# Places in the engines' orders changed in the opening, the first steady tile and the tail of an encoder step

## The chip, the cores and the metric

The kernel is one program on all 8 cores of a Trainium2 chip, and no core talks to another. A time is the device time of one execution, in microseconds (us), of the slowest core. A comparison runs the kernel before beside the changed one on the same chip.

## What is computed

One layer of a streaming encoder over 2 sequences of 16384 rows of 1024 channels, and 8 short sequences of 64 rows with caches. Each row h goes through

```
u = rms_norm(h) @ w_in                       # 1024 -> 5376 columns
qA,kA,vA,zA, qB,kB,vB,zB, gA,gB = split(u)   # q and k of both mixers: rms_norm per head
oA = window attention (8 q heads, 2 kv heads, 2 chunks of 64 back + own, ALiBi, sinks)
oB = band attention   (8 heads, 8 chunks back + own, bias by clipped distance)
m  = sigmoid(gA)*((oA*silu(zA)) @ w_o_win) + sigmoid(gB)*((oB*silu(zB)) @ w_o_band)
h  = h + m @ w_out
y  = h + sigmoid(rms_norm(h) @ w_ple_gate) * (p @ w_ple)
```

The last normalised keys and values come out too. The short sequences see cached keys and values ahead of their own.

## The kernel before

Each core has 4096 prompt rows, 32 tiles of 128 rows, numbered 4 to 35; tiles 0 to 3 are the 512 rows before, of which only keys and values are needed. Tile 36 (`SM`) is the core's short sequence of 64 rows. Everything of one layer stays in SBUF. Every engine has an order written out by hand, and semaphores alone tie the engines together; an engine runs its own order strictly, so a step that waits holds all that stands behind it.

Three parts follow each other. The **opening** handles tiles 0 to 7 in a mixed order while the weights arrive; its second half is the stretch from `x_tr(7)` on, in which tiles 4, 5 and 6 get their last steps and tile 7 its projection. The **steady loop** runs t = 7 to 34: TensorE does attention of tile t, the input projection of n = t + 1 and the dense steps of t - 1 (and `ow` of t). The **tail** handles t = 35 and tile 36.

Steps of TensorE (`pe`, lines 254 to 937): `inproj(t, piece, lo, hi)` projects one piece of w_in (v, k, a, qb, qa, za, zb, g0 to g3) in 8 matmuls, of which lo to hi are issued; `q_tr`, `k_tr`, `a_tr`, `z_tr` transpose through PSUM; `scores(t, u)` forms the score block u of 7 (0 and 1 window, 2 to 6 band); `pv(t, mixer, half, [u])` multiplies with the values; `ow`, `ob`, `out`, `pg`, `ple` are the dense steps after attention. `s_pair`, `s_scores`, `s_pv` are the same for tile 36.

Steps of ScalarE (`act`): `xs(t)` squares and sums a tile of x from its f32 load; `sq` squares a piece for its norm; `e(t, u)` is the exponential of a score block; `tz`, `gate`, `tp` are tanh; `v_out`, `ka_out`, `kb_out`, `q_out`, `at` copy out of PSUM; `h_cast`, `h_sum` prepare the second norm. Steps of VectorE (`dve`): `xs` (a small step behind ScalarE's), `ss` sums squares per head, `norm` writes the normalised piece, `em` multiplies an exponential with its bias table, `on` normalises the attention output, `z`, `gow`, `gob`, `merge`, `x1`, `gpl`, `x2` are gates and residuals; `pg_gain` multiplies the eight blocks of W_pg with the norm's gain once, in the opening; `k_keep`, `a_keep`, `v_keep` write what goes out as cache. Steps of GpSimd (`pool`): `rx`, `rs`, `rh` are powers of -1/2, `gated` multiplies with the gate, `cut` zeroes a corner of an exponential, and the weight loads are issued here. SyncE (`sp`) issues, in order, the DMA transposes ("turns") of q, k, z, m and h in the steady loop, the stores of y and the loads of x.

PSUM has five banks for `psmm`, handed out first in, first out (`Banks`): a step takes the bank that was given back longest ago, and waits until that bank's former content has been read. So moving a step on TensorE also changes whose reader each later step waits for. The reader that frees a bank is named in `FREED`, for example:

```
"qa": lambda t: [(d_qan, nq(t))], "qb": lambda t: [(d_qbn, nq(t))],
```

that is, the bank of qa is free when `norm(t, "qa")` of VectorE has run. `d_x1` (of `x1`) frees the banks of `out`.

In the tail the cached keys are loaded by GpSimd (`skb` in four parts, `ska`) into the room of the weight pieces qb and qa, turned by SyncE, and multiplied by a gain on ScalarE (`a_ska`, `a_skb`) before `s_scores(0)` and `s_scores(2)` read them. SyncE waits for all five loads at once (`ld_ck, 16 * 5`), and the z turns of tile 35, on which `ow(35)` rests, stand behind the five turns.

## Time and profile before

| | |
|---|---|
| runs | 1208.39, 1211.44, 1212.24 us; median 1211.44 |
| the profiled execution | 1207.16 us, span 1205.6 us |
| spans of the eight cores | 1203.0 to 1205.6 us, granted clock 0.996 to 0.997 |
| VectorE, ScalarE, GpSimd busy | 60%, 53%, 39% of the span |
| TensorE by 40 slices of 30 us | first slice 4 tenths, last two 7 tenths, all others 8 or 9 or more |

The page divides the span into 40 slices; a digit is the busy share in tenths. A stop of TensorE is seen in its timeline as the bracket behind a group: how long the engine stood idle ahead of it, and which instruction's end let it go on. The instructions before the arrow of a tile's name are the writers, those after it the readers' inputs: `actT<-mbuf` writes actT from mbuf.

### The profile page before, as it was taken

What the parts mean: (1) busy time and instruction counts of PE and PEld (TensorE: products, weight loads), DVE (VectorE), ACT (ScalarE), POOL (GpSimd) and SP (SyncE); (2) the same over time, 40 slices, a digit from 0 to 9 for tenths busy, and PEclk for the clock granted to TensorE, in tenths of its full rate; (3) what the DMA queues carried; (4) which work ended last, traced back from release to release, by engine and by line L of the source; (5) the groups of instructions that cost most, each with busy time, mean ns of one, the idle gap of its engine ahead of it and who ended that gap; (6) DMA issues with size and microseconds to landing.
All of it is one profiled execution on the core that took longest, in us unless ns stands there. A gap on an engine that the chain in (4) does not pass through costs nothing.

```text
span 1205.6 us, 24081 instructions; the slowest of 8 cores (1203.0 to 1205.6 us)
## 1 busy us (share of the span) xinstructions
PE 1156.1 (96%) x8216; PEld 562.9 (47%) x8216; DVE 728.7 (60%) x1491; ACT 636.3 (53%) x983; POOL 472.3 (39%) x518
## 2 busy tenths in 40 slices
PE   4989899999999999999999999999999999999977
PEld 2544444444444444444444444444444444444433
DVE  3665635656665556666655566566655566666655
ACT  3674435555455555555455555554455555554542
POOL 4732214344433344344433443344333444444350
PEclk9999999999999999999999999999999999999999
DMA  9999252333333333333333322333333333433382
GB/s 191 199 180 169 45 109 52 66 81 87 74 82 83 79 79 66 67 83 83 78 78 87 78 66 62 81 86 79 79 82 83 74 70 81 100 85 94 100 120 75
DMA packets 177894, 108.82 MB, mean 90 GB/s; under 512 B 155824, under 2 KB 161072, under 8 KB 175696
## 3 DMA queue, kind: packets, MB, share of 16 engines
q1 hardware_dynamic: 159520, 73.17, 24.4%
q0 software_dynamic: 18256, 34.12, 17.5%
q8 instruction: 69, 1.13, 0.4%
q14 instruction: 49, 0.40, 0.1%
HBM read 80.83 MB, written 21.50 MB: 85 GB/s over the span
## 4 chain that ended last, share of the span: by engine, by line
PE 88%; DMA 3%; DVE 2%; issue 2%; POOL 2%; ACT 1%; SPq 1%; ACTq 0%; DVEq 0%; POOLq 0%
PE psmm L322 48%; PE psmm L467 26%; PE pso L446 4%; PE pss L414 4%; PE psmm L484 2%; PE pss L405 2%; POOL st L1807 1%; DMA W_in<-w_in 1%; SPq L1995 1%; DMA y<-xb 1%; DMA xb<-xm 1%; DMA W_in<-ckw 1%; PE psmm L901 0%; ACT ET L1039 0%; PE psmm L826 0%
## 5 line engine op out<-in xcount | busy, mean ns | idle before, releaser
L322 PE MATMUL psmm<-W_in,xT 128*128 128x512 bf16 (+1 forms) x2776 | 640.1, 371 | 2.2 <-DVE qkn L1346 0.9
L322 PEld LDWEIGHTS psmm<-W_in,xT 128*128 128x128 bf16 x2776 | 243.2, 98 | 246.0 <-issue 15.3
L1039 ACT ACTIVATE ET<-pss 128x1024 bf16<-128x1024 f32 x213 | 217.2, 1020 | 156.1 <-PE pss L414 132.3
L1807 POOL TENSOR_TENSOR st<-st,mhalf 128x8 f32<-128x8 f32 (+1 forms) x137 | 192.5, 1411 | 40.3 <-DVE st L1325 37.3
L1057 ACT ACTIVATE tg<-psmm,st 128x512 bf16<-128x512 f32 x128 | 87.9, 687 | 189.4 <-PE psmm L322 189.3
L1818 POOL TENSOR_TENSOR zs<-ont,zs 128x256 bf16<-128x256 f32 x126 | 83.8, 666 | 193.2 <-DVE ont L1421 193.1
L1395 DVE TENSOR_TENSOR ET<-ET,tabAs 128x1024 bf16<-128x1024 bf16 x64 | 44.1, 689 | 130.9 <-ACT ET L1039 130.9
L467 PE MATMUL psmm<-W_pg,actT 128*128 128x512 bf16 x512 | 116.1, 379 | 4.9 <-DMA actT<-mbuf 2.4
L467 PE MATMUL psmm<-W_out,actT 128*128 128x512 bf16 x512 | 116.6, 379 | 0.4
L1483 DVE SCALAR_TENSOR_TENSOR psmm<-t1t,psmm 128x512 f32<-128x512 f32 x64 | 41.7, 692 | 99.9 <-PE psmm L484 99.9
L982 ACT ACTIVATE scr<-psmm 128x512 f32<-128x512 f32 (+1 forms) x137 | 70.8, 517 | 52.2 <-PE psmm L322 51.9
L1798 POOL TENSOR_TENSOR st<-st,mhalf 128x2 f32<-128x2 f32 x37 | 37.6, 1017 | 137.4 <-DVE st L1310 137.3
L1074 ACT ACTIVATE t1t<-psmm,stq 128x512 f32<-128x512 f32 x64 | 43.7, 686 | 85.1 <-PE psmm L467 85.1
L1321 DVE TENSOR_REDUCE st<-scr 128x8 f32<-128x512 f32 (+1 forms) x137 | 79.6, 581 | 12.9 <-ACT scr L982 12.8
L1395 DVE TENSOR_TENSOR ET<-ET,tabBs 128x1024 bf16<-128x1024 bf16 x64 | 46.5, 727 | 67.2 <-ACT ET L1039 66.1
L467 PEld LDWEIGHTS psmm<-W_pg,actT 128*128 128x128 bf16 x512 | 49.7, 98 | 64.9 <-issue 5.0
L446 PEld LDWEIGHTS pso<-vb,ET 128*128 128x128 bf16 x1280 | 60.4, 98 | 41.3 <-issue 5.2
L467 PEld LDWEIGHTS psmm<-W_out,actT 128*128 128x128 bf16 x512 | 49.1, 98 | 61.1 <-DVE qkn L1346 7.5
L414 PE MATMUL pss<-qbT,kbT 64*128 64x128 bf16 x1280 | 63.8, 219 | 5.4 <-ACT ET L1039 4.7
L446 PE MATMUL pso<-vb,ET 128*128 128x65 bf16 x1280 | 65.3, 194 | 2.9 <-DVE ont L1421 2.3
L1325 DVE TENSOR_SCALAR st<-st 128x8 f32<-128x8 f32 (+1 forms) x137 | 64.0, 467 | 4.9
L1443 DVE SCALAR_TENSOR_TENSOR t1t<-tg,psmm 128x512 f32<-128x512 bf16 x64 | 43.8, 687 | 36.6 <-PE psmm L467 36.6
(211 smaller groups left out, 1350.4 us busy)
## 6 DMA issues: line engine op xcount, KB each, us to landing
y<-xb SPq DMA_DIRECT2D x32, 512.0 KB, 2.9
xb<-xm SPq DMA_DIRECT2D x29, 512.0 KB, 3.6
W_in<-w_in POOLq DMA_DIRECT2D x9, 1024.0 KB, 32.6
xT<-xmT POOLq DMA_DIRECT2D x28, 256.0 KB, 3.8
W_out<-xh POOLq DMA_DIRECT2D x4, 512.0 KB, 8.9
pT<-pmT POOLq DMA_DIRECT2D x32, 64.0 KB, 2.4
W_out<-w_out POOLq DMA_DIRECT2D x2, 1024.0 KB, 41.4
W_pg<-w_pg POOLq DMA_DIRECT2D x2, 1024.0 KB, 33.3
```

What stands on the lines that cost most here:

```text
L322: i = pe.matmul(bank[:, 0:w], xa[:, c * 128:(c + 1) * 128], W_in[ri][:, c, :], start=(c == 0), stop=(c == 7))
L414: i = pe.matmul(ps_s[:, hh * 512 + hq * 128:hh * 512 + (hq + 1) * 128], kbT[rows, slot_b(kt), cs], qbT[par][rows, cs], start=True, stop=True)
L446: i = pe.matmul(ps_o[:, hq * 65:(hq + 1) * 65], E[:, hh * 512 + hq * 128:hh * 512 + (hq + 1) * 128], v_ap, start=(u == first and hq == 0), ...
L467: i = pe.matmul(bank[:], actT[:, (k0 + c) * 128:(k0 + c + 1) * 128], Wt[:, c, nb * 512:(nb + 1) * 512], start=(c == 0), stop=(c == kc - 1))
L982: act.activation(out=buf[:, 0:w], in_=ps_mm[bank_of[nm, t]][:, 0:w], func=AF.Square)._wait_ge(mm[nm], n_(t)).then_inc(done, 1)
L1039: act.activation(out=E[:], in_=ps_s[:], func=AF.Exp)._wait_ge(m_sc, g).then_inc(a_e, 1)
L1057: act.activation(out=tg[t % 2][:, i * 512:(i + 1) * 512], in_=ps_mm[bank_of[f"g{i}", t]][:], func=AF.Tanh, scale=rxh_of(t))._wait_ge(mm["g ...
L1321: dve.tensor_reduce(out=a_, in_=v3(scr[scr_of[nm, t]][:, 0:64 * nh], 64), axis=AX.X, op=ALU.add)._wait_ge(sqd, n_(t)).then_inc(d_rd, 1)
L1325: dve.tensor_scalar(out=a_, in0=a_, scalar1=st[:, st_of(t) + 55:st_of(t) + 56], scalar2=None, op0=ALU.add)._wait_ge(d_rd, rd_n[0]).then_in ...
L1395: dve.tensor_tensor(out=E[:], in0=E[:], in1=tab[:, rel * 1024:(rel + 1) * 1024], op=ALU.mult)._wait_ge(a_e, nsc(t, u)).then_inc(d_em, 1)
L1807: pool.tensor_tensor(out=st[:, o + 26 + c:o + 26 + c + nh], in0=st[:, o + c:o + c + nh], in1=mhalf[:, 0:nh], op=ALU.pow)._wait_ge(rdy, n_( ...
L1818: pool.tensor_tensor(out=z_ap, in0=on3, in1=z_ap, op=ALU.mult)._wait_ge(d_on, npv(t, j)).then_inc(p_zs, 1)
```

## The change

Orders alone are changed, and two semaphores. In the opening's second half steps of TensorE, ScalarE, VectorE and GpSimd change places. For tile 7 alone, `xs(8)` moves behind `e(7,1)` and `e(7,2)` on ScalarE and behind `em(7,1)` and `on(7,0)` on VectorE, and `rx(8)` behind `cut(7)` on GpSimd. In the tail, `pg(34)` and the second half of tile 36's z projection go behind other steps, the loads of the cached keys start in two pairs, and the gain of `skbT` moves from ScalarE to VectorE. The two loads of W_pg, one semaphore before, get one each, and `pg_gain` waits only for the half that it reads. The arithmetic is the same.

```diff
-    ld_ow, ld_ob, ld_out, ld_pg, ld_pl = sem("ld_ow"), sem("ld_ob"), sem("ld_out"), sem("ld_pg"), sem("ld_pl")
+    ld_ow, ld_ob, ld_out, ld_pl = sem("ld_ow"), sem("ld_ob"), sem("ld_out"), sem("ld_pl")
+    ld_pg = [sem(f"ld_pg{i}") for i in range(2)]
...
 TensorE, opening
             inproj(7, "a")
+            q_k_there(6, 2); scores(6, 2)
+            inproj(7, "qb", 0, 4)
             out(4)
-            q_k_there(6, 2); scores(6, 2)
             pv(6, "A", 0, [1])
-            inproj(7, "qb")
+            inproj(7, "qb", 4, 8)
...
             pv(6, "B", 0, [4])
+            q_k_there(6, 6); scores(6, 6)
+            inproj(6, "g0", 0, 4)
             z_tr(3, ("th", 4, 0), mbuf, 0, (a_hc, 1))
             z_tr(3, ("th", 4, 1), mbuf, 1, (d_hc, 1))
-            q_k_there(6, 6); scores(6, 6)
-            inproj(6, "g0", 0, 4)
...
             k_tr(7)
+            inproj(6, "g1")
+            pv(6, "B", 0, [6])
             pg(4)
-            pv(6, "B", 0, [6])
             ple(4)
...
+            inproj(6, "g2", 0, 4)
             ow(5); ob(5)
+            inproj(6, "g2", 4, 8)
             pv(6, "B", 1, [2, 3, 4, 5, 6])
-            inproj(6, "g1")
+            inproj(6, "g3")
...
-            inproj(6, "g2")
+            inproj(7, "za")
             out(5)
-            inproj(6, "g3"); inproj(7, "za")
+            inproj(7, "zb")
...
-            inproj(7, "zb")
+            inproj(7, "g0", 0, 4)
             pg(5); ple(5)
-            inproj(7, "g0"); inproj(7, "g1")
+            inproj(7, "g0", 4, 8)
+            inproj(7, "g1")
 TensorE, tail
-            s_pair(("z", SM), ("za", "zb"), 4, 8, mm["z"])
             q_tr(SM, "qb"); q_tr(SM, "qa")
             pv(t, "B", 0, [5])
+            k_tr(SM); a_tr(SM)
+            pv(t, "B", 0, [6])
+            s_pair(("z", SM), ("za", "zb"), 4, 8, mm["z"])
+            pv(t, "B", 1, [2, 3, 4, 5, 6])
             pg(t - 1)
-            pv(t, "B", 0, [6])
-            pv(t, "B", 1, [2, 3, 4, 5, 6])
             ple(t - 1)
-            k_tr(SM); a_tr(SM)
 ScalarE, opening: v_out(7) ahead of at(3); gate(6,1) ahead of tp(4); gate(6,2), gate(6,3) ahead of at(5);
 tz(7,0) ahead of h_cast(5); tz(7,1) ahead of at(6)
 ScalarE, tile 7
                 e(t, 0)
-                xs(n)
+                if t > 7:
+                    xs(n)
                 e(t, 1)
+                if t == 7:
+                    e(t, 2)
+                    xs(n)
                 sq(n, "qa"); sq(n, "a")
-                e(t, 2)
+                if t > 7:
+                    e(t, 2)
 ScalarE, tail
+            kb_out(SM); ka_out(SM)
+            act.mul(skaT, skaT, gcol[:, 0:1])._wait_ge(tr_ska, 16).then_inc(a_ska, 1)
             buf = take(("za", SM), (d_z, nz(SM, 0)))
...
-            act.mul(skaT, skaT, gcol[:, 0:1])._wait_ge(tr_ska, 16).then_inc(a_ska, 1)
             tp(t - 1, 0); tp(t - 1, 1)
-            kb_out(SM); ka_out(SM)
-            act.mul(skbT, skbT, gcol[:, 2:3])._wait_ge(tr_sk, 16 * 4).then_inc(a_skb, 1)
 VectorE, opening
                 for c in range(c0, c1):
...
-                                      op0=ALU.mult)._wait_ge(ld_pg, 32).then_inc(d_pg, 1)
+                                      op0=ALU.mult)._wait_ge(ld_pg[c // 4], 16).then_inc(d_pg, 1)
...
             z(6, 1)
+            em(6, 0)
             ss(7, "qa")
-            em(6, 0)
+            at(2, ("tm", 4, 1), 4, (mm["ob"], n2(4, 1)))
             norm(7, "qa")
             em(6, 1)
-            at(2, ("tm", 4, 1), 4, (mm["ob"], n2(4, 1)))
             ss(7, "a")
             on(6, 0)
             norm(7, "a")
+            on(6, 1)
             x1(4, 0); x1(4, 1)
             h_cast(4)
             ss(7, "qb")
-            on(6, 1)
+            ss(7, "k")
+            pg_gain(0, 2)
             norm(7, "qb")
-            ss(7, "k")
+            pg_gain(2, 4)
             norm(7, "k")
             h_sum(4)
             em(6, 2)
             at(3, ("th", 4, 1), 6, (mm["out"], n2(4, 1)))
-            pg_gain(0, 6)
             em(6, 3)
-            pg_gain(6, 8)
+            pg_gain(4, 8)
...
+            z(7, 0)
             h_cast(5)
             h_sum(5)
-            z(7, 0)
 VectorE, tile 7
-                xs(n)
+                if t > 7:
+                    xs(n)
                 em(t, 1)
+                if t == 7:
+                    on(t, 0)
+                    xs(n)
                 ss(n, "qa"); ss(n, "a")
-                on(t, 0)
+                if t > 7:
+                    on(t, 0)
 VectorE, tail: norm(SM,"a"), a_keep ahead of h_sum(34); v_keep ahead of em(35,3); on(35,2) ahead of the z step;
 on(35,3) ahead of gpl(34)
+            dve.tensor_scalar(out=skbT, in0=skbT, scalar1=gcol[:, 2:3], scalar2=None, op0=ALU.mult)._wait_ge(
+                tr_sk, 16 * 4).then_inc(d_skb, 1)
             s_em(0)
 GpSimd
-            rows(W_pg, w_pg, 0, 4, ld_pg)
+            rows(W_pg, w_pg, 0, 4, ld_pg[0])
             gated(5, 0)
-            rows(W_pg, w_pg, 4, 8, ld_pg)
+            rows(W_pg, w_pg, 4, 8, ld_pg[1])
...
+            rs(7, "k")
             gated(6, 1)
-            rs(7, "k")
 tile 7: rx(8) behind cut(7); tail:
             rs(SM, "qb")
-            gated(t, 1)
+            pool.wait_ge(mm["qb"], nq(SM))
...
+            ck_load(0); ck_load(1)
             rs(SM, "qa")
             rs(SM, "k")
-            pool.wait_ge(mm["qb"], nq(SM))
-            for i in range(4):
-                pool.dma_start(out=skb[:, i * 512:(i + 1) * 512], in_=ckb[i * 128:(i + 1) * 128, :]).then_inc(ld_ck, 16)
+            ck_load(2); ck_load(3)
+            gated(t, 1)
+            rs(SM, "a")
             pool.wait_ge(mm["qa"], nq(SM))
             pool.dma_start(out=ska, in_=ckw[:, :]).then_inc(ld_ck, 16)
...
-            rs(SM, "a")
```

## Rows read from the trace of the kernel before

**Rows 1.** The page, busy time of TensorE: us, share of the span, instructions.
```profile
PE 1156.1 (96%) x8216; PEld 562.9 (47%) x8216; DVE 728.7 (60%) x1491; ACT 636.3 (53%) x983; POOL 472.3 (39%) x518
```
**Rows 2.** Windows of 3 us: length, TensorE busy, granted clock, DMA share, GB/s.
```profile
183.00:186.00 3.00, 3.00 (x18) 0.50 0.00 0
...
1155.00:1158.00 3.00, 0.86 (x4) 1.00 1.74 163
```
**Rows 3.** Timeline of TensorE, opening: start, length, group, idle before and its releaser.
```profile
112.57 0.62 PE L379 MATMUL psmm<-identb,mbuf 128*128 128x128 bf16 x8
114.67 0.28 PE L446 MATMUL pso<-va,ET 128*128 128x65 bf16 x4 [1.48 <-DVE ET L1395]
...
136.25 3.61 PE L467 MATMUL psmm<-W_pg,actT 128*128 128x512 bf16 x16 [1.86 <-DVE W_pg L1494]
...
172.23 0.39 PE L405 MATMUL pss<-qaT,kaT 64*128 64x512 bf16 x2
```
**Rows 4.** Timeline of VectorE, opening and tile 34.
```profile
116.06 0.69 DVE L1346 TENSOR_TENSOR qkn<-psmm,st 128x512 bf16<-128x512 f32 x1 [1.53 <-POOL st L1807]
...
132.04 2.46 DVE L1494 TENSOR_SCALAR W_pg<-W_pg,cons_s 128x1024 bf16<-128x1024 bf16 x6
...
1117.46 1.59 DVE L1395 TENSOR_TENSOR ET<-ET,tabBs 128x1024 bf16<-128x1024 bf16 x1 [0.24 <-ACT ET L1039]
```
**Rows 5.** Timeline of GpSimd, opening and tile 34.
```profile
114.02 2.01 POOL L1807 TENSOR_TENSOR st<-st,mhalf 128x8 f32<-128x8 f32 x1 [9.41 <-DVE st L1325]
...
125.36 1.64 POOL L1807 TENSOR_TENSOR st<-st,mhalf 128x8 f32<-128x8 f32 x1 [2.29 <-DVE st L1325]
...
1117.24 1.27 POOL L1834 TENSOR_TENSOR tg<-tg,cons_s 128x512 f32<-128x512 f32 x1 [1.40 <-DVE tg L1362]
```
**Rows 6.** The tile W_pg: issues of its two loads, and their time to landing.
```profile
L1771 POOL DMA_DIRECT2D W_pg<-w_pg x2: 582/586/591, 90.5 to 91.7; - x2
...
DMA to landing us min/median/max: 30.7/33.3/35.9
```
**Rows 7.** Timeline of TensorE, tiles 7 and 8.
```profile
182.31 0.40 PE L414 MATMUL pss<-qbT,kbT 64*128 64x128 bf16 x8 [4.28 <-ACT ET L1039]
...
188.05 3.62 PE L467 MATMUL psmm<-W_out,actT 128*128 128x512 bf16 x16
...
212.26 0.39 PE L405 MATMUL pss<-qaT,kaT 64*128 64x512 bf16 x2
...
218.00 0.40 PE L414 MATMUL pss<-qbT,kbT 64*128 64x128 bf16 x8
...
222.16 3.62 PE L467 MATMUL psmm<-W_out,actT 128*128 128x512 bf16 x16
```
**Rows 8.** Timelines of SyncE's queue and of ScalarE, opening's end and tile 7.
```profile
162.95 1.32 SPq L1995 DMA_TRANSPOSE actT<-zs  x1
...
173.90 0.34 SPq L2036 DMA_DIRECT2D xb<-xm  x1
...
180.19 1.06 ACT L972 ACTIVATE scr<-xb 128x1024 bf16<-128x1024 f32 x1 [6.26 <-DMA xb<-xm]
```
**Rows 9.** Timelines of GpSimd, SyncE's queue and TensorE, tail.
```profile
1149.10 2.23 POOL L1962 DMA_DIRECT2D W_in<-ckb  x4
1151.29 0.57 POOL L1964 DMA_DIRECT2D W_in<-ckw  x1
...
1157.54 7.41 SPq L1995 DMA_TRANSPOSE W_in<-W_in  x5
...
1165.77 2.60 SPq L1995 DMA_TRANSPOSE actT<-zs  x2
...
1168.69 0.28 PE L779 MATMUL pss<-qaT,kaT 64*128 64x256 bf16 x2 [2.94 <-ACT ET L1232]
1169.58 3.31 PE L467 MATMUL psmm<-W_ow,actT 128*128 128x512 bf16 x8 [0.61 <-DMA actT<-zs]
```
**Rows 10.** The page, DMA issues: size, median us from issue to landing.
```profile
pT<-pmT POOLq DMA_DIRECT2D x32, 64.0 KB, 2.4
```

More of the change, by code:

```diff
@@ L452, in _ @@
             DENSE = {"ow": (W_ow, 0, 4, ld_ow, 16, d_ow), "ob": (W_ob, 4, 4, ld_ob, 16, d_ob),
-                     "out": (W_out, 0, 8, ld_out, 32, d_x1), "pg": (W_pg, 0, 8, ld_pg, 32, a_tp)}
+                     "out": (W_out, 0, 8, ld_out, 32, d_x1), "pg": (W_pg, 0, 8, ld_pg[0], 16, a_tp)}
             def dense(t, nm, nb, lo, hi, *ready):
@@ L1188, in _ @@
             kb_out(7)
+            gate(6, 1)
             tp(4, 0); tp(4, 1)
             at(4, ("tz", 5, 0), 7, (mm["pg"], n2(4, 1)))
-            gate(6, 1)
+            gate(6, 2)
+            gate(6, 3)
             at(5, ("tm", 5, 0), 9, (mm["ow"], n2(5, 1)))
-            gate(6, 2)
+            tz(7, 0)
             h_cast(5)
             h_sum(5)
-            gate(6, 3)
-            tz(7, 0)
+            tz(7, 1)
             at(6, ("th", 5, 0), 11, (mm["out"], n2(5, 1)))
-            tz(7, 1)
             tp(5, 0); tp(5, 1)
@@ L1698, in _ @@
             ss(SM, "a")
+            norm(SM, "a"); a_keep(SM)
             h_sum(t - 1)
             em(t, 2)
-            norm(SM, "a"); a_keep(SM)
+            v_keep(SM)
             em(t, 3)
-            v_keep(SM)
+            on(t, 2)
             dve.wait_ge(tr_lo, 16 * ntr(SM - 2, 0))
@@ L1931, in _ @@
                 xT_load(t + 2) if t + 2 <= SM else None
-                rx(n)
+                if t > 7:
+                    rx(n)
                 cut(t)
+                if t == 7:
+                    rx(n)
                 rs(n, "qa")
@@ L1956, in _, with ck_load @@
             rs(SM, "qb")
-            gated(t, 1)
+            pool.wait_ge(mm["qb"], nq(SM))
+            def ck_load(i):
+                pool.dma_start(out=skb[:, i * 512:(i + 1) * 512], in_=ckb[i * 128:(i + 1) * 128, :]).then_inc(ld_ck, 16)
+            ck_load(0); ck_load(1)
             rs(SM, "qa")
             rs(SM, "k")
-            pool.wait_ge(mm["qb"], nq(SM))
-            for i in range(4):
-                pool.dma_start(out=skb[:, i * 512:(i + 1) * 512], in_=ckb[i * 128:(i + 1) * 128, :]).then_inc(ld_ck, 16)
+            ck_load(2); ck_load(3)
+            gated(t, 1)
+            rs(SM, "a")
             pool.wait_ge(mm["qa"], nq(SM))
```

9 lines of the change are left out of this document (4 added, 5 removed).

## Prediction

> **What bounds the kernel now.** I read four views, in this order. The page's busy times: the TensorE stream is 96% of the span [rows 1], and in the steady tiles it has no idle time, so only stretches where TensorE stands still can be won. The windows of 3 us with the granted clock: after TensorE stood still it is 0.50 of full speed at 183 us, its lower level, while the stop within 1155 to 1158 us left it at 1.00 [rows 2]. The timeline of TensorE names each stop and who ended it: five small ones between 113 and 142 us (the first and the fourth stand in [rows 3]), one of 4.28 us in steady tile 7 [rows 7], two in the tail [rows 9]. The timelines of the other engines then say what each stop waited for and what else that engine has queued. The three regions of the diff are just these three.
>
> The profiled execution took 1207.16 us (span 1205.6), the median of the runs is 1211.44, 0.35% above it. The sum is made in the profiled execution's time and the gain is then taken from the median.
>
> **Opening's second half, old cost.** From the end of the eight transposes (issued from 112.57 us, 0.45 us) at 113.02 to the start of tile 7's scores at 172.23 us lie 59.2 us [rows 3]. The matmuls in it, counted in the issue distances that the same rows show (0.87 us for four of 512 columns, 0.33 us for one scores group, 3.45 us for a dense step of 16), come to about 50.0 us. So 9.2 us are waits. Named are 1.48, 1.41, 1.50, 1.86 and 0.54 us, 6.8 us in all; some 2.4 us are crumbs, the half microsecond by which out(4) waits inside for the VectorE copy at(2) the largest.
>
> **Opening, new order, step by step.** em(6,0) now comes ahead of ss(7,"qa"), so pv(6,"A",0,[0]) no longer waits 1.48 us. What is late next is a bank: counting the five-bank queue through both orders, out(4)'s first bank now comes from qa(7) (before: zb(6)), and that is free only when norm(7,"qa") ends, at 116.06 + 0.69 [rows 4]. TensorE would reach out(4) at 113.02 + 0.13 + 0.87 + 0.33 + 0.87 = 115.2 us, so it waits about 1.4 us there. The queries' power on GpSimd sets that time (2.01 us, otherwise 1.64 [rows 5]). Behind it out(4) runs unbroken, because the VectorE copy at(2) is now done before. The waits on on(6,0), on(6,1) and norm(7,"a") go, since x1(4), ss and norm stand behind on(6,1). The scores of u = 4 to 6 now find ScalarE in h_cast, sq(7,"k") and h_sum between the exponentials: about 0.3, 0.6 and 0.3 us. The z transposes and pv(5) wait some 0.25 us each for norm(7,"k") and em(6,2).
>
> The gain of W_pg: its two loads were issued at 90.5 and 91.7 us and landed after 30.7 and 35.9 us [rows 6], so at 121.2 and 127.6 us. The split semaphore lets the first four gains run from about 126 us, in the shadow of the powers. The last four run at about 132 us, 1.64 us for four by the six that took 2.46 us [rows 4]. With g1(6) moved ahead, pg(4) is reached at about 133.3 us with the gains just done: the 1.86 us go. The ScalarE copy's 0.54 us before ow(5) go behind half of g2(6). New there: ow(5)'s second bank waits for x2(4,1), 0.3 us, and pg(5) for the ScalarE copy, 0.15 us. The sum of new waits is 3.5 us, and I leave 0.8 us for crumbs.
>
> The moved gains have a price of their own. The trace shows VectorE and GpSimd holding each other: an em of VectorE took 1.59 us, and the first 1.05 us of it lie beside a GpSimd multiply that was running when it began [rows 4, 5]. pg_gain(0,2) and (2,4) now fall beside rs(7,"qb") and rs(7,"k"), and norm(7,"qb") and norm(7,"k") stand behind them with less than 1 us of slack. From nothing (each hidden) to the two powers' 2 x 1.64 us (each gain waits one out); I take 0.8 us. Waits after: 3.5 + 0.8 + 0.8 = 5.1 us. The opening gains 9.2 - 5.1 = 4.1 us, bounds 1.5 and 6.5.
>
> On this the Trainium skill's page "SBUF — State Buffer" (Who interferes with whom) speaks against the change: a VectorE instruction in a two-port mode, tensor_scalar among them, and a GpSimd instruction shut each other out for their whole length. The 1.59 us agree with it. By that rule alone the opening would gain 2.5 us less than by my 0.8 us.
>
> **Tile 7.** TensorE stops 4.28 us before scores(7,2), because e(7,1) stands behind xs(8) on ScalarE and xs(8) waits for the x load, which lands at 180.19 us [rows 7, 8]. The clock then falls. From 182.31 to out(6) at 188.05 us are 5.74 us, where tile 8 needs 4.16 us (218.00 to 222.16) [rows 7], so the fall costs 1.6 us: 5.9 us in all. The change puts xs(8) behind e(7,1) and e(7,2), and on VectorE behind em(7,1) and on(7,0). The stop goes, but the load is no earlier. It hangs on pg(5) through SyncE's queue: z_turn(6,0) at 162.95, x_load(8) at 173.90, landing 180.19 [rows 8], 17.4 us after pg(5)'s end at 162.8. What is late next is norm(8,"qa"), which frees the bank of out(6)'s second half; its shortest chain is xs 1.2, sq 0.6, ss 0.9, power 1.64 and norm 0.7 us, so 5.0 us after the landing, or 22.4 us after pg(5). TensorE reaches that bank 0.86 + 0.86 + 1.73 + 1.73 + 3.45 us of matmuls after pg(5) (ple, half of g0, g1, ow, g2 and g3), and then 9.9 + 0.9 us into the tile (tile 8: 212.26 to 222.16 [rows 7]): 19.4 us. So a stop of about 3.0 us stands in place of 4.28. e(7,3) is late too, but its first reader is beyond that stop.
>
> Does the clock fall again? It fell after 4.28 us; it did not in the stop of some 2 us before pg(34) [rows 2]. 3.0 us is nearer to the second, so I take no fall: tile 7 gains 5.9 - 3.0 = 2.9 us, with a fall 1.3 us.
>
> The Trainium skill's page "TensorE: Matmul & The Clock Gate" (What's actually happening) puts it the other way about: half rate is the default and activity releases it. By that rule a stop of 3.0 us may bring the half rate back, which makes it the second rival.
>
> **Tail.** The chain before is SyncE's. GpSimd issues the four cached-key loads behind rs(36,"k") at 1149.10 and ska at 1151.29; five turns start at 1157.54 when all have landed; z_turn(35,0) at 1165.77 stands behind them; ow(35) starts at 1169.58 when it lands [rows 9]. So ow(35) comes 12.0 us after the last cached load. The change issues two of the four at 1144.3, behind rs(36,"qb"), and the other two still at 1149.1. ska slips behind gated(35,1) and rs(36,"a"), to about 1152.4. It landed 6.2 us after its issue with four loads ahead, when the first turn starts [rows 9]; with two of them done long before I take 3.5 us, between that and the 2.4 us of the small pT loads [rows 10], the nearer end being the latter: 1155.9. The two ends give 1154.8 and 1158.6. ow(35) comes at 1167.9, a gain of 1.6 us, bounds -1.1 and 2.8.
>
> The rest lies beside it. pg(34) still waits for the h transposes (landed 1157.1). The z tanh now waits for ska's turn, at about 1158.5, and frees g0's bank at 1160.3, just ahead of TensorE. The skb gain goes from ScalarE to VectorE (about 0.9 us by two W_pg gains of half its width) and off the way of s_e(0), so the 2.94 us before s_scores(1) go [rows 9]; but TensorE then only arrives sooner at ow(35) and waits there some 4.5 us. The clock is likely to fall as before: the eight matmuls of ow took 3.31 us where eight take 1.73 [rows 9]. If that cover were gone nothing else would be earlier than 1163.4 us.
>
> **Sum.** 4.1 + 2.9 + 1.6 = 8.6 us: 1207.2 becomes 1198.6, and the median 1211.4 becomes 1202.8 us. A difference under 0.3% (3.6 us) can't be told from none.
>
> **Rivals.** Times are against the median.
> - The clock falls again in tile 7, or the load lands later than 17.4 us after pg(5): tile 7 gains 1.3 us, 1204.4 us. For it: the clock fell twice after stops of this order; against: the stop before pg(34) left it alone. Chance 0.20.
> - The tail gives nothing, because ska, now issued last and later, lands no sooner: 1204.4 us. For it: its new place; against: half the bytes are out of its way. 0.12.
> - More than forecast: the opening's new waits are mostly hidden (+2.4), or the stop before ow(35) is short enough for the clock to stay (+1.6): about 1199 us. 0.18.
> - VectorE and GpSimd hold each other up fully at the moved gains: 2.5 us less, 1205.3 us; with new bank waits as well the opening gains nothing, 1207 us. 0.11.
> - Slower: VectorE runs in order, and pg_gain(0,2) now stands ahead of norm(7,"qb"), norm(7,"k") and em(6,2). If W_pg's first half lands after 126 us, every microsecond of lateness holds TensorE one for one. It decides from 8.6 us beyond that slack, a landing at about 135 us where this trace has 121.2; a landing at 139 us gives 1215.5 us. 0.03.
>
> The forecast has the rest, 0.36. Faster: 0.36 + 0.20 + 0.12 + 0.18 and half of the 0.11, less 0.03 for chance between runs, gives 0.89. Slower 0.03, same 0.08. The range reaches from 1197 us (opening 6.5, tile 7 2.9, tail 2.8 and its clock) to 1208 us (opening 1.5, tile 7 1.3, tail 0.5).
>
> **What would show it.** In the profile after: no stop before pv(6,"A",0,[0]), one of about 1.4 us before out(4) put down to norm(7,"qa"); no stop before pg(4); tile 7's scores starting near 168 us. In tile 7 one stop inside out(6) put down to norm(8,"qa"), about 3 us, and the granted clock at 1.00 behind it. In the tail the first turn near 1155.9 less the 7.0 us gained before it, and ow still put down to the z transposes. I am wrong in the mechanism if tile 7 stops elsewhere, or if the opening's waits for exponentials exceed 2 us.

## Result, and the profile after

The changed kernel took 1201.24 us (median; 1200.17 to 1202.65), the kernel before 1210.83 us beside it on the same chip: ratio 0.9922, 95% interval 0.9908 to 0.9935. The forecast was 1202.8 us. Executions in which the cores of one die run at a lower granted clock, which every one of these kernels can have, are left out of the medians and ratios here. The profiled execution took 1201.66 us with a span of 1200.1 us on core 2, 5.5 us less than before; the other seven cores ended at 1192.0 to 1199.1 us.

The time is that of the slowest core, so I measured four distances on every core, from the timeline of TensorE. The last column is from the first scores of tile 35 (the last one) to the end.

```
median of the 8 cores, us     h transposes of  tile 7  tiles 8-34  tile 35 to end
                              tile 4 to tile 7
before                        59.7             39.4    921.7       70.8
after                         55.7             35.7    921.7       70.1
core 0 before (the slowest)   59.66            40.03   921.70      71.64
core 2 after  (the slowest)   55.28            35.98   921.70      71.95
```

The steady loop's median is the same to 0.1 us. The slowest core gained 4.38 in the opening and 4.05 us in tile 7, lost 0.31 in the tail, and started its transposes 2.62 us later than core 0 did before (115.19 against 112.57; between 111 and 115 us on the cores of either kernel): together the 5.5 us.

**Opening.** The timeline of TensorE after, core 2; the first line answers to the first of [rows 3]:

```profile
115.19 0.62 PE L380 MATMUL psmm<-identb,mbuf 128*128 128x128 bf16 x8
115.65 0.28 PE L447 MATMUL pso<-va,ET 128*128 128x65 bf16 x4
...
119.06 3.63 PE L468 MATMUL psmm<-W_out,actT 128*128 128x512 bf16 x16 [0.95 <-DVE qkn L1356]
...
128.33 0.40 PE L415 MATMUL pss<-qbT,kbT 64*128 64x128 bf16 x8 [0.50 <-ACT ET L1045]
...
132.09 0.61 PE L380 MATMUL psmm<-identb,mbuf 128*128 128x128 bf16 x8 [0.44 <-DVE qkn L1362]
...
136.69 3.61 PE L468 MATMUL psmm<-W_pg,actT 128*128 128x512 bf16 x16 [0.42 <-DVE W_pg L1504]
...
170.47 0.39 PE L406 MATMUL pss<-qaT,kaT 64*128 64x512 bf16 x2
```

No wait stands before pv any more, one of 0.95 us stands before out(4), put down to the norm of qa as forecast, and pg(4) waits 0.42 instead of 1.86 us. From the transposes' end (115.19 + 0.45) to 170.47 are 54.8 us, less the 50.0 us of matmuls 4.8 us of waits, where I had 5.1. The waits that the timeline names in it are 0.95, 0.50, 0.44, 0.42 and 0.24 us, 2.55 us in all; the other 2.3 us, by the same count of the matmuls, are crumbs, idle times too short for the timeline to name. Timelines of VectorE and GpSimd after, core 2 [rows 4, 5]:

```profile
118.31 0.69 DVE L1356 TENSOR_TENSOR qkn<-psmm,st 128x512 bf16<-128x512 f32 x1 [1.42 <-POOL st L1825]
...
128.56 0.88 DVE L1504 TENSOR_SCALAR W_pg<-W_pg,cons_s 128x1024 bf16<-128x1024 bf16 x2
...
130.15 0.87 DVE L1504 TENSOR_SCALAR W_pg<-W_pg,cons_s 128x1024 bf16<-128x1024 bf16 x2
...
116.64 1.64 POOL L1825 TENSOR_TENSOR st<-st,mhalf 128x8 f32<-128x8 f32 x1 [9.41 <-DVE st L1335]
...
127.87 3.24 POOL L1825 TENSOR_TENSOR st<-st,mhalf 128x8 f32<-128x8 f32 x2 [3.39 <-DVE st L1335]
```

The power ahead of the norm took 1.64, not 2.01 us. The moved gains lie wholly inside the two powers (127.87 to 131.11), and neither engine was held there: 0.44 us a gain, 1.62 us a power.

**Tile 7.** Timelines of TensorE, SyncE's queue, ScalarE and VectorE after, core 2 [rows 7, 8]:

```profile
176.20 0.40 PE L415 MATMUL pss<-qbT,kbT 64*128 64x128 bf16 x8
...
183.09 2.76 PE L468 MATMUL psmm<-W_out,actT 128*128 128x512 bf16 x12 [1.70 <-DVE qkn L1356]
...
172.17 0.33 SPq L2060 DMA_DIRECT2D xb<-xm  x1
...
176.64 1.11 ACT L1042 ACTIVATE ET<-pss,cons_s 128x1024 bf16<-128x1024 f32 x1 [1.58 <-PE pss L415]
177.97 1.06 ACT L978 ACTIVATE scr<-xb 128x1024 bf16<-128x1024 f32 x1 [0.21 <-DMA xb<-xm]
...
182.34 0.69 DVE L1356 TENSOR_TENSOR qkn<-psmm,st 128x512 bf16<-128x512 f32 x1
```

The stop before scores(7,2) (4.28 us) is gone; one of 1.70 us has come inside out(6), four matmuls in, put down to norm(8,"qa"). On core 2 the granted clock stayed at its upper level; core 4 had a stop of 2.81 us there, and its clock fell. Windows of 3 us behind the stop (columns as in [rows 2], with those of the other engines between), core 2 and then core 4, and the TensorE line of core 4:

```profile
183.00:186.00 3.00, 2.91 (x20) 1.47 (x20) 2.55 (x9) 0.00 (x0) 3.00 (x4) 1.00 0.28 59
...
182.00:185.00 3.00, 2.95 (x8) 1.08 (x9) 2.43 (x7) 0.00 (x0) 3.00 (x4) 0.59 0.29 59
```
```profile
182.05 4.45 PE L468 MATMUL psmm<-W_out,actT 128*128 128x512 bf16 x12 [2.81 <-DVE qkn L1356]
```

**Tail.** Timelines of GpSimd, SyncE's queue and TensorE after, core 2 [rows 9]:

```profile
1138.40 1.17 POOL L1980 DMA_DIRECT2D W_in<-ckb  x2
...
1143.35 1.20 POOL L1980 DMA_DIRECT2D W_in<-ckb  x2
...
1146.85 0.62 POOL L1989 DMA_DIRECT2D W_in<-ckw  x1
...
1158.61 0.94 POOL L1995 DMA_DIRECT2D W_in<-cvb  x1
...
1149.69 8.45 SPq L2019 DMA_TRANSPOSE W_in<-W_in  x5
...
1158.97 2.61 SPq L2019 DMA_TRANSPOSE actT<-zs  x2
...
1163.85 3.57 PE L468 MATMUL psmm<-W_ow,actT 128*128 128x512 bf16 x8 [4.16 <-DMA actT<-zs]
```

ska landed 2.8 us after its issue, and the first turn comes 21.5 us after tile 35's first scores, before 23.6. But the five turns took 8.45 us instead of 7.41, and z's turn landed 4.88 us after its issue instead of 3.81: each gives back one of the two microseconds won. Core 3 of the same execution, SyncE's queue, GpSimd and TensorE:

```profile
1154.72 2.56 SPq L2019 DMA_TRANSPOSE actT<-zs  x2
...
1155.20 0.94 POOL L1995 DMA_DIRECT2D W_in<-cvb  x1
...
1157.42 1.89 PE L468 MATMUL psmm<-W_ow,actT 128*128 128x512 bf16 x8 [1.16 <-DMA actT<-zs]
```

There z landed after 2.70 us and the eight matmuls of ow took 1.89 us and not 3.57, 32.1 us after tile 35's first scores instead of 35.7. Cores 3, 4, 6 and 7 have ow at 31.6 to 32.6 us, cores 0, 1, 2 and 5 at 34.8 to 35.8; before, all eight were at 33.9 to 36.3 us. In what follows "ow's start" is this distance.

### The profile page after: what moved, and what is told of

It is laid out like the page before. It is cut to its first block, busy times and chain, and to the rows that moved or that the text cites. A ratio compares the mean times of both kernels' runs of the same rounds, so it can differ in the third digit from the quotient of the medians.

```text
span 1200.1 us, 24081 instructions; the slowest of 8 cores (1192.0 to 1200.1 us)
## 1 busy us (share of the span) xinstructions
PE 1156.6 (96%) x8216; PEld 563.2 (47%) x8216; DVE 729.0 (61%) x1492; ACT 635.3 (53%) x982; POOL 473.7 (39%) x518
## 4 chain that ended last, share of the span: by engine, by line
PE 88%; DVE 3%; DMA 3%; POOL 2%; issue 2%; ACT 1%; SPq 1%; ACTq 0%; DVEq 0%; POOLq 0%
PE psmm L323 48%; PE psmm L468 26%; PE pso L447 4%; PE pss L415 4%; PE psmm L485 2%; PE pss L406 2%; POOL st L1825 1%; DMA W_in<-w_in 1%; SPq L2019 1%; DMA y<-xb 1%; DMA xb<-xm 0%; PE psmm L907 0%; ACT ET L1045 0%; DMA actT<-zs 0%; DVE xb L1480 0%
## 5 line engine op out<-in xcount | busy, mean ns | idle before, releaser
L1825 POOL TENSOR_TENSOR st<-st,mhalf 128x8 f32<-128x8 f32 (+1 forms) x137 | 192.5, 1411 | 41.7 <-DVE st L1335 38.8
L468 PE MATMUL psmm<-W_ow,actT 128*128 128x512 bf16 x256 | 62.3, 387 | 4.4 <-DMA actT<-zs 4.2
## 6 DMA issues: line engine op xcount, KB each, us to landing
W_pg<-w_pg POOLq DMA_DIRECT2D x2, 1024.0 KB, 31.5
```

The costliest lines, as they stand in the source:

```text
L468: i = pe.matmul(bank[:], actT[:, (k0 + c) * 128:(k0 + c + 1) * 128], Wt[:, c, nb * 512:(nb + 1) * 512], start=(c == 0), stop=(c == kc - 1))
L1825: pool.tensor_tensor(out=st[:, o + 26 + c:o + 26 + c + nh], in0=st[:, o + c:o + c + nh], in1=mhalf[:, 0:nh], op=ALU.pow)._wait_ge(rdy, n_( ...
```

## Experiments

**Each part alone.** e1 has the opening's edits and the two semaphores of W_pg, e2 those of tile 7, e3 those of the tail, the rest is as before; their lines stand in the diff of the change. For e2, for example, against the kernel before:

```diff
                 e(t, 0)
-                xs(n)
+                if t > 7:
+                    xs(n)
                 e(t, 1)
+                if t == 7:
+                    e(t, 2)
+                    xs(n)
```

> Only the opening's moves and the split W_pg semaphore are put into the kernel before; tile 7 and the tail keep the old orders. Theory (three separate gains that add up): from the z transposes at about 112 us to tile 7's scores 55.3 to 55.7 us instead of 59.6, and tile 7 as before or longer, about 40 us, since the x load hangs on pg(5), which now lies 0.86 us nearer to tile 7. So 3.5 to 4.4 us less than before, about 1206.8 against 1210.8. Rival (one gain that only moves the stop): tile 7's stop grows by most of what the opening won, tile 7 takes 43 us or more, and the time is within 1.5 us of before.

> Only xs(8) and rx(8) are moved for tile 7. Theory: the stop before scores(7,2) goes, with the clock's fall behind it, and a shorter one stands inside out(6), put down to norm(8,qa): 1.4 us if ScalarE's order sets it (xs behind e(7,2)), since the load then lands before e(7,2) is done. Tile 7 takes 35.6 to 36 us instead of 39 to 40.4, so 3.5 to 4 us less. Rival (my recorded sum): the stop inside out(6) is about 3 us or more, set by the landing of the load, tile 7 takes 37.2 us and the gain is 2.9 us or, with a fall of the clock, 1.3 us.

> Only the tail's moves. Theory: the first turn of the cached keys starts 2 us sooner on every core (21.4 us after tile 35's first scores instead of 23.6), but ow(35) comes sooner only where the last cached value load is issued behind the z turn of tile 35: there 31.6 to 32.6 us after tile 35's scores, elsewhere about 35 us as before. As the slowest core counts, 0 to 2 us less than before. Rival (my recorded sum): 1.6 us on every core, with little spread between the cores.

```
                 us       ratio to before [95%]      opening     tile 7        ow's start
e1_open_only     1205.21  0.9957 [0.9936, 0.9979]   55.3-57.3   38.7-42.5     33.9-35.7
e2_tile7_only    1207.55  0.9971 [0.9958, 0.9984]   59.7-63.8   35.7-38.8     34.5-36.7
e3_tail_only     1210.04  0.9983 [0.997, 0.9997]    59.7-64.6   38.0-41.7     31.5-35.4
```

The first column is a median; the kernel before has 1211.38 us beside these three. The three parts give 0.43, 0.29 and 0.17%, together 0.89% where the whole gives 0.78%: within the intervals they add up. Each shortens its own distance only. The long openings of e2 and e3 are no work of their edits: seven and six of the eight cores stop before out(4) for the load of W_out, for 0.5 to 2.9 us, and the 2.9 us are on core 4 of e3, which takes 64.6 us. In e1 the stop of 3.2 to 4.9 us before scores(7,2) is as it was, with the clock down behind it (on core 2 four matmuls of 512 columns took 1.89 us, otherwise 1.04); in e2, where the opening's waits stand, tile 7 still gets its 35.7 us on the cores where the load is in time. In e3 ow comes latest, at 35.4 us, on core 0, the only one whose last load of cached values is issued ahead of z's turn.

The runs e4 to e7, e10 and e11 were made once each. What is read from them are distances on their eight cores; their times alone tell little.

**The cached keys earlier.** All five loads stand ahead of `rs(36,"qa")`, the power of tile 36's window queries.

```diff
             rx(SM)
+            pool.wait_ge(mm["qb"], nq(SM))
+            ck_load(0)
             cut(t)
+            ck_load(1)
             gated(t, 0)
             rs(SM, "qb")
-            pool.wait_ge(mm["qb"], nq(SM))
-            ck_load(0); ck_load(1)
+            ck_load(2); ck_load(3)
+            pool.wait_ge(mm["qa"], nq(SM))
+            pool.dma_start(out=ska, in_=ckw[:, :]).then_inc(ld_ck, 16)
             rs(SM, "qa")
             rs(SM, "k")
-            ck_load(2); ck_load(3)
             gated(t, 1)
             rs(SM, "a")
-            pool.wait_ge(mm["qa"], nq(SM))
-            pool.dma_start(out=ska, in_=ckw[:, :]).then_inc(ld_ck, 16)
```

> The changed kernel, and in the tail GpSimd issues all five loads of cached keys into its idle places ahead of rs(36,qa): one behind rx(36), one behind cut(35), two and ska behind rs(36,qb). Theory (SyncE's queue of the five turns ahead of the z turn is what ow(35) waits for): the first turn starts 19.0 to 19.3 us after tile 35's first scores, straight behind the h turns, instead of 21.2 to 21.5; the z turn then waits for pg(34) alone; ow(35) comes 30.5 to 31.6 us after tile 35's scores on every core, where the changed kernel has 31.6 to 35.8, its eight matmuls take 1.9 us and ow to the end 34.6 us. Rival (the z turn is slowed by what shares the DMA engines, whenever it starts): the turns start sooner, but ow(35) still lies near 35 us on several cores and the clock falls there.

It took 1196.93 us in a single run, the kernel before 1208.84. Core 2, SyncE's queue and TensorE:

```profile
1147.22 6.49 SPq L2020 DMA_TRANSPOSE W_in<-W_in  x5
...
1155.21 2.61 SPq L2020 DMA_TRANSPOSE actT<-zs  x2
...
1160.04 1.89 PE L468 MATMUL psmm<-W_ow,actT 128*128 128x512 bf16 x8 [1.83 <-DMA actT<-zs]
```

The first turn comes at 19.2 us on all cores (before 22.9 to 24.1, changed kernel 21.2 to 21.5), z's turn is issued at 27.2 to 27.9, ow starts at 31.0 to 32.4 us on all eight and takes 1.89 us on all. So in the changed kernel the loads' place still set ow, as the prediction read it; only its gain was taken back. Here too z needs 3.3 to 5.2 us to land, though the nearest loads of cached values are issued 3.2 to 3.9 us ahead of its turn and 2.4 to 4.7 us behind.

**y, x and the square of tile 7's rows earlier.** SyncE stores y(4) and loads x(7) ahead of z_turn(6,0), and xs(8) goes ahead of e(7,2).

```diff
                 if t == 7:
-                    e(t, 2)
                     xs(n)
+                    e(t, 2)
...
-            z_turn(6, 0)
             y_store(4); x_load(7)
+            z_turn(6, 0)
```

> The changed kernel, and SyncE stores y of tile 4 and loads x(7) ahead of the z turns of tile 6, so that x(8) is asked for 3 us sooner; and xs(8) goes to ScalarE between e(7,1) and e(7,2). Theory (the stop inside out(6) is set by xs standing behind e(7,2), then by the chain xs, ss, power, norm): x(8) lands 12.5 to 13.5 us after pg(5) instead of 15 to 17, the stop shrinks from 1.38 to about 0.6 us and tile 7 takes about 34.9 us instead of 35.7. Rival (the load's landing is what counts and cannot be had sooner, because the store of y(5) holds it): landing 15 us or more, e(7,2) late, and a stop of 1.5 us or more before scores(7,3) in its place.

1198.98 us in a single run. Tile 7 takes 35.5 us on all eight cores with a stop of 1.20 us, where the changed kernel has 35.7 to 38.8. The spread goes, since no core waits for the x load; the stop is twice what I expected (0.6). Core 3, ScalarE, VectorE, TensorE:

```profile
173.01 1.05 ACT L978 ACTIVATE scr<-xb 128x1024 bf16<-128x1024 f32 x1
...
177.71 0.37 ACT L1003 ACTIVATE va<-psmm,st 128x128 bf16<-128x128 f32 x1 [1.24 <-POOL st L1816]
177.97 0.59 ACT L988 ACTIVATE scr<-psmm 128x512 f32<-128x512 f32 x1
...
178.59 0.69 DVE L1331 TENSOR_REDUCE st<-scr 128x8 f32<-128x512 f32 x1 [0.53 <-ACT scr L988]
...
179.91 0.68 DVE L1356 TENSOR_TENSOR qkn<-psmm,st 128x512 bf16<-128x512 f32 x1
...
180.65 2.76 PE L468 MATMUL psmm<-W_out,actT 128*128 128x512 bf16 x12 [1.20 <-DVE qkn L1356]
```

The square is done at 174.1, but norm(8,"qa") stands on VectorE behind ss(8,"qb"), that waits for ScalarE's sq(8,"qb"), and that stands behind va_out(8), which waits 1.24 us for a power of GpSimd. Moving one of these was not tried.

**W_pg's two loads under one wait.** The gains wait for both, in the changed order.

```diff
-    op0=ALU.mult)._wait_ge(ld_pg[c // 4], 16).then_inc(d_pg, 1)
+    op0=ALU.mult)._wait_ge(ld_pg[0], 32).then_inc(d_pg, 1)
...
-    rows(W_pg, w_pg, 4, 8, ld_pg[1])
+    rows(W_pg, w_pg, 4, 8, ld_pg[0])
```

> The changed kernel with one semaphore for both loads of W_pg again; the places of the gains stay. Theory (the split is not needed, since the first gains run 1 us after the second load has landed): from the z transposes to tile 7's scores 55.3 to 55.7 us as in the changed kernel, the first gains unmoved. Rival (recorded: the split lets the first four run early): the first gains start later by up to 1.5 us, norm(7,qb) and norm(7,k) behind them, and the stretch takes 56.5 us or more.

1204.43 us in a single run. The first gains now wait for the load on every core, 0.9 to 3.8 us; norm(7,"qb") and norm(7,"k") stand behind them, and the opening takes 56.5 to 60.2 us instead of 55.3 to 57.1. Core 4, VectorE, TensorE and a window:

```profile
129.72 0.88 DVE L1504 TENSOR_SCALAR W_pg<-W_pg,cons_s 128x1024 bf16<-128x1024 bf16 x2 [3.77 <-DMA W_pg<-w_pg]
...
131.25 1.04 PE L323 MATMUL psmm<-W_in,xT 128*128 128x512 bf16 x4 [3.28 <-DVE qkn L1362]
```
```profile
134.00:137.00 3.00, 3.00 (x18) 1.55 (x16) 2.31 (x6) 2.21 (x5) 0.00 (x0) 0.64 0.00 0
```

The split semaphore carries part of the gain, and this is the path of the rival "slower": VectorE waits 3.77 us for a late load, and TensorE 3.28 us behind it. After these 3.28 us of standing still the clock fell here too.

The same run shows what the moved gains cost beside another partner. On cores 0, 1, 5, 6 and 7 a pair of them now lies beside a GpSimd product (`gated`), where the changed kernel has it beside a power, and takes 1.15 to 1.30 us instead of 0.88; on three of these cores the product grows too, from 0.67 to 0.8 or 0.9 us. Core 6, VectorE, GpSimd:

```profile
127.92 1.29 DVE L1504 TENSOR_SCALAR W_pg<-W_pg,cons_s 128x1024 bf16<-128x1024 bf16 x2 [2.31 <-DMA W_pg<-w_pg]
...
128.04 0.89 POOL L1836 TENSOR_TENSOR zs<-ont,zs 128x256 bf16<-128x256 f32 x1
```

**out(4) as early as before.** The half of qb(7) goes behind it again.

```diff
             q_k_there(6, 2); scores(6, 2)
-            inproj(7, "qb", 0, 4)
             out(4)
+            inproj(7, "qb", 0, 4)
```

> The changed kernel, with out(4) ahead of the first half of inproj(7,qb) again. Theory (the stop before out(4) is the bank of qa(7), freed by norm(7,qa), because qb(7) took the bank ahead): out(4) starts at once in the bank of zb(6) and stops inside, before its second half's bank, for about 1.8 us less the 0.87 us it does meanwhile; the sum of the stops in that place stays within 0.5 us of 0.95 and the stretch at 55.3 to 56.3 us. Rival (something else holds out(4), the ScalarE copy of the m transposes): the stop stands ahead of out(4) as before.

1207.58 us in a single run. Core 1, then core 4, TensorE:

```profile
115.53 1.02 PE L468 MATMUL psmm<-W_out,actT 128*128 128x512 bf16 x4
117.48 2.76 PE L468 MATMUL psmm<-W_out,actT 128*128 128x512 bf16 x12 [0.92 <-DVE qkn L1356]
```
```profile
117.63 6.09 PE L468 MATMUL psmm<-W_out,actT 128*128 128x512 bf16 x16 [3.73 <-DMA W_out<-w_out]
```

On core 1 the same wait for norm(7,"qa") stands four matmuls into out(4), and the opening takes 55.3 us: the bank sets the time, wherever out(4) stands. On cores 0, 2, 4 and 6 W_out has not landed when out(4) comes: they stop for 2.9 to 4.1 us and take 58.8 to 61.0 us, core 4 with the clock down (6.09 us for 16 matmuls, otherwise 3.63). So the half of qb(7) ahead of out(4) buys nothing against the bank, but 2.5 to 3.9 us against a weight that is late. That is by cores on which W_out lets out(4) go equally late: 4.84 us after the transposes' start the opening takes 58.8 us here and 56.2 in e10 (4.85), at 5.68 us 61.0 here and 57.1 in the changed kernel (5.73). I had not seen this, since I read core 0 of the trace of before; cores 2, 4 and 6 of the same trace stop for W_out for 1.09, 0.74 and 0.88 us. Core 2 of before, TensorE:

```profile
116.22 3.61 PE L467 MATMUL psmm<-W_out,actT 128*128 128x512 bf16 x15 [1.09 <-DMA W_out<-w_out]
```

**What stretches z's turn.** In the changed kernel's execution and its repetition below, ow's delay behind the issue of z's turn goes with the issue of the last load of cached values on GpSimd:

```
last value load issued, us after z's turn     cores   z's issue to ow, us
-0.66 to -0.06                                6       4.5 to 6.0
+0.33, +0.34                                  2       4.2, 4.4
+0.48 to +1.12                                5       2.66 to 2.83
+2.18 to +2.27                                3       3.2 to 3.35
```

Two edits of the changed kernel tell whether the load is the cause:

```diff
 e10_last_values_late
+            pool.wait_ge(mm["ow"], n2(t, 0))
             cv_load(3)
 e11_last_values_early
+            cv_load(3)
             gated(t, 2)
             gated(t, 3)
-            cv_load(3)
```

> The changed kernel with one wait more on GpSimd: the last load of cached values is issued only when ow's first half is done, so no small packets of this core stand beside the transpose of z. Theory that this load stretches z's transpose: it lands within 3.5 us of its issue on all cores, ow starts 31.5 to 32.8 us after the last tile's first scores everywhere, and is 1.9 to 2.4 us long. Theory that ow comes late because the cached keys' transposes end late: nothing moves, four or so cores stay at 34.8 to 35.8 us. The sum against the accumulated cached values comes later then, and may cost some us behind ow; only the way to ow is read.

> The changed kernel with the last load of cached values issued two GpSimd multiplies earlier, some 4 us. Theory that its packets stretch z's transpose when they run beside it: they are through before it on most cores, and ow starts at 31.5 to 33 us on most. Theory that the keys' transposes set it: the load now runs beside these, they grow by 0.5 us or more and ow stays late on as many cores as before or more.

e10 took 1199.71 us in a single run, and on all eight cores ow starts 2.60 to 2.75 us after the issue of z's turn, which is little more than the 2.6 us that the queue spends on the two of them. Core 0, SyncE's queue, TensorE, GpSimd:

```profile
1156.79 2.59 SPq L2020 DMA_TRANSPOSE actT<-zs  x2
...
1159.40 1.89 PE L468 MATMUL psmm<-W_ow,actT 128*128 128x512 bf16 x8 [1.04 <-DMA actT<-zs]
...
1161.23 0.94 POOL L1995 DMA_DIRECT2D W_in<-cvb  x1 [3.89 <-PE psmm L468]
```

The load was the cause of that part, the length of z's landing in the changed kernel. Nothing is lost behind ow (34.5 to 35.3 us to the end on seven cores). ow's start is 31.8 to 34.0 us, not below 32.8 everywhere: on three cores the keys' turns themselves ended late (they took 7.9 to 8.5 us), and what lengthens these is open. e11 (1202.82 us, a single run) tells little: the load was issued at 29.6 to 31.5 us as before, since GpSimd stood for 3.7 to 5.6 us ahead of it (a wait that the profile gives to nothing on seven cores), and two gate products now stood behind it.

**Both edits together, and the changed kernel again.** e8 has the edits of e4 and e5.

> The changed kernel with both edits that the last looks spoke for: the cached-key loads in front of the powers of the tail (as in e4_keys_early), and y's store, its load and the square of the tile's rows put ahead (as in e5_y_first). Theory that the gains lie in separate stretches: tile 7 takes 35.5 us on all eight cores, the way from the last tile's first scores to ow 31 to 32.5 us with ow at 1.89 us, ow to the end 34.6 us; the slowest core, now held by its late ow, comes 4 to 6 us under the changed kernel of the same chip, 1195 to 1197 us, ratio to it 0.995 to 0.997. Rival, that what is won ahead is lost in the shared memory since all eight cores then transpose at the same moment: turns over 9 us, and no more than 1 us under the changed kernel.

> The changed kernel itself once more, beside the one with both edits on the same chip. Both theories: 1200 to 1203 us, and a split of ow's start over the cores into about 32 and about 35 us after the last tile's first scores. If the split follows the chip's cores (0, 1, 2 and 5 late) it is a matter of place; if it falls on other cores, of the moment.

```
                    median us   ratio to before [95%]      slowest core, profiled
e8_both             1196.17     0.9885 [0.9866, 0.9904]    1193.4
e9_changed_again    1204.02     0.994  [0.9918, 0.9963]    1203.1
```

Both edits take 0.55% off the changed kernel (0.9885 / 0.994). Tile 7 is 35.5 us and ow 1.89 us on every core, and the spans lie within 3.4 us, where e9's lie within 10. e9 came out above the expected 1203: on five of its cores tile 7 took 38.4 to 39.6 us, with stops of 2.4 to 2.8 us. Late were the ow of cores 0, 4, 5 and 7 this time, so being late is not tied to particular cores.

**How long a stop brings the clock down.** The stop inside out(6) stands on all cores of the changed kernel and in the experiments that move xs(8), with different lengths. Up to 2.1 us the twelve matmuls behind it always took 2.76 us, as at the upper clock; from 2.12 to 2.85 us they did so on some cores and took 4.0 us or more on others; the two longer stops (3.18 us in e4, 3.35 in e10) brought the clock down. The ends of the mixed range are core 6 of e10, granted clock 0.51 behind the stop, and core 1 of e4, 1.00. TensorE of either:

```profile
180.54 4.43 PE L468 MATMUL psmm<-W_out,actT 128*128 128x512 bf16 x12 [2.12 <-DVE qkn L1356]
```
```profile
182.70 2.76 PE L468 MATMUL psmm<-W_out,actT 128*128 128x512 bf16 x12 [2.85 <-DVE qkn L1356]
```

**All value loads late.** e12 adds to e8 that the last three wait for z's turn to land.

```diff
-            cv_load(1)
             k_gain(SM)
-            cv_load(2)
             a_gain(SM)
             gated(t, 2)
             gated(t, 3)
+            pool.wait_ge(tr_lo, 16 * ntr(t, 0))
+            cv_load(1)
+            cv_load(2)
             cv_load(3)
```

> The kernel of e8_both with the last three loads of cached values issued on GpSimd only when z's transpose has landed; the first stays where it is. Theory that the small packets of the value loads stretch the transposes of the cached keys and of z: the gain of the key band on VectorE, which waits for the keys, starts before 29.5 us after the last tile's first scores instead of 30.2 to 31.4, ow starts at 30.0 to 30.8 us on all cores instead of 30.8 to 32.0, at 1.89 us, and the median comes 0.5 to 1 us under that of e8_both, some 1195 us. Rival, that the five key transposes take this long by themselves with all cores transposing at once: the gain starts at 30 to 31.5 us and ow at 30.8 to 32 us as before, and the time is that of e8_both within 0.5 us. In either case the loads end before the sums that use them, 7 us behind ow, so nothing is lost there; were it lost, ow to the end would be over 35.5 us on most cores.

1215.27 us, on another chip, on which the kernel before takes 1216.82 us: ratio 1.0 [0.9983, 1.0017]. The whole gain is gone, if e8 gains on this chip what it gained on the other, which was not measured. Core 0, TensorE, GpSimd and VectorE:

```profile
1181.56 0.62 PE L818 MATMUL pso<-W_in,ET 128*64 128x65 bf16 x8 [12.62 <-DMA W_in<-cvb]
...
1152.59 1.71 POOL L1852 TENSOR_TENSOR W_in<-W_in,cons_s 128x512 f32<-128x512 f32 x1
...
1162.12 1.83 POOL L1996 DMA_DIRECT2D W_in<-cvb  x2 [4.72 <-DMA actT<-zs]
...
1168.98 0.88 POOL L1996 DMA_DIRECT2D W_in<-cvb  x1 [5.03 <-issue]
...
1151.54 1.64 DVE L1405 TENSOR_TENSOR ET<-ET,tabBs 128x1024 bf16<-128x1024 bf16 x1
```

Half of the theory held: ow waits for no transpose on any core (its start is 31.1 us on six, where it was 30.8 to 32.0). The rest failed. I had the loads landed before the sums that use them, 7 us behind ow. But GpSimd stood for 5.0 to 7.9 us ahead of the last one (5.03 on core 0, which the profile gives to nothing), so that there it was issued only 7 us behind ow; it landed another 12.6 us later (8.4 to 14.3 on the eight cores), and TensorE stood 12.62 us. SyncE's copies of the caches were issued between 1164.3 and 1166.9 us; that they are what made the load slow is not shown. And GpSimd's product of the keys moved ahead, beside an em of VectorE: 1.71 and 1.64 us, where e8 has 1.28 and 0.69 us, and z's turn was issued at 28.2 us on six cores, instead of 27.2 to 27.8. How much earlier the keys' turns landed can't be read: VectorE reaches their gain at 30.9 us on six cores and waits for them on none, where in e8 it got to it at 30.2 to 31.4 us and waited on seven.

## Why the prediction came out as it did

The time came out 1.6 us under the forecast. The terms behind it were not all right.

- **Opening, 4.1 us: measured 4.4, in part by luck.** Where W_out has landed the bank of qa(7) sets out(4), as e7 shows; 0.95 us and not 1.4, mostly since the power ahead took 1.64 us. The terms that were mis-sized cancel: for named waits and for engines holding each other I had 3.5 and 0.8 us, and 2.55 us came; for crumbs I had 0.8 us, without a reason, and 2.3 us came, as many as the 2.4 before. z_tr and pg(4) waited 0.44 and 0.42 us where I had 0.25 and nothing.
- **Opening, the gains.** The 0.8 us for VectorE and GpSimd holding each other did not come: beside powers a gain takes its 0.44 us. e6 shows that this is no property of the gains, since beside a product two of them take 1.15 to 1.30 us instead of 0.88. I had priced them by an em beside a product, and the change puts them beside another partner. By the rule of the Trainium skill's page "SBUF — State Buffer" (Who interferes with whom), a tensor_scalar in a two-port mode and a GpSimd instruction shut each other out for their whole length; the gains beside products agree with it, those beside powers do not, and the measurement decides. The em, whose 1.59 us I put down to the same rule, is an instruction with two SBUF inputs, which the same section has contend with a GpSimd instruction that reads SBUF; the 1.64 us in e12 agree with that.
- **Opening, what I did not see.** On several cores out(4) waits for W_out and not for the bank: 1.3 to 2.8 us after, up to 4.1 in e7. Core 0 of the trace before, the one I read, shows no such wait; three other cores of it show 0.7 to 1.1 us.
- **Tile 7, 2.9 us: measured 4.05 on the slowest core.** The step that was mis-sized is the landing. The chain from xs(8) to norm's end is 177.97 to 183.03, 5.06 us (forecast 5.0), and TensorE reaches the bank 19.5 us after pg(5) (19.4). But xs(8) began 16.1 us after pg(5), on six cores 15.8 to 16.1, not 17.4. In the trace of before the load lands 16.4 to 18.0 us after pg(5) on the eight cores, so that core 0's 17.4 was one value of a spread. On cores 0, 3, 5, 6 and 7 it waits for no load at all, only behind e(7,2) on ScalarE, and the stop is 1.38 us: there the wait had changed from a transfer to the order. 16.1 + 5.06 - 19.5 = 1.7 us is the stop that stands there.
- **Tile 7, "3.0 us is nearer to the second, so I take no fall": wrong.** Core 4 stood 2.81 us and its clock fell to 0.59, tile 7 took 38.78 us instead of 35.7. In e2 it fell after 2.78 and not after 2.38 us, in e6 after 3.28 and not after 2.13 us. Nor does the length alone decide, as the experiments show. The stop before pg(34), which I took for some 2 us, is 2.45 us long, and so lies where both happen. The two stops over 2.85 us inside out(6) both brought the clock down, so at the 3.0 us of my own sum the first rival, 1204.4 us, would likely have come. The smaller stop saved the forecast, and that is luck. The Trainium skill's page "TensorE: Matmul & The Clock Gate" (What's actually happening), by which activity releases full rate and half is the default, made that fall a rival; core 4's fall agrees with it.
- **Tail, 1.6 us: measured in ow's start, nothing on four cores, some 3 on the other four.** The front of the chain was right (first turn 2.0 us earlier, ska 2.8 us from issue to landing for 3.5). The step that failed is that turns and z's landing keep their length. I checked what stood ahead of them on SyncE and not what else GpSimd's queue moves beside them; e10 shows that the last load of cached values stretches z's turn by 1.6 to 3.4 us (4.2 to 6.0 less 2.6). Where it misses it, TensorE's stop ahead of ow is 1.1 to 1.2 us and not 4.1 to 4.9, and on cores 3, 4 and 7 the clock stays, which gives 1.7 us more (1.89 against 3.57); core 6, with a stop of 2.48 us, is between (2.35). That the keys' turns took 8.45 us instead of 7.41 on core 2 is the other part, and its cause is open.
- **Rivals.** "The tail gives nothing" happened on the cores that set the end, for another reason than its own; of "more" the tail's half, the clock that stays, happened on three of the others. VectorE and GpSimd did not shut each other out at the moved gains, since these lay beside powers. The slower one did not happen either, but e6 walks its path.
- **The sum against the slowest core.** 4.4 + 4.05 - 0.3 is 8.1 us, and the median core gained 8.8; the profiled slowest one gained 5.5, since it was a core that had started 2.6 us later. A gain by the slowest core depends on which core that is, and my sum had no term for it. The medians of the runs differ by 9.6 us.

## What to carry to other kernels

When a stop is taken out of a hand-written order, recompute what is late next from the order itself: after such a move the wait is often no longer the transfer but the step that now stands ahead. Price a stop that stays with both clock levels unless a row of the same length decides it. Read the step on all cores before pricing it: one core of a trace can show no wait for a load that holds three others. Before moving loads earlier or later, list every queue that moves packets in that window: one load of cached values issued just ahead of a transpose cost 1.6 to 3.4 us, and issued late it held TensorE for 12.6 us.
